# One-core encoder layer: queries asked for ahead of the maxima, merged transfers of queries, keys and outputs, later stores of the recurrence

## The chip, the cores and the metric

The kernel runs on one core of a Trainium2 chip. The metric is device time of one execution in microseconds (us), median of several runs. The core has TensorE (PE), VectorE (DVE), ScalarE (ACT), GpSimd (POOL) and SyncE (SP); in this kernel nearly every DMA is issued by SP, in the order in which its program lists them, and 16 DMA engines move the data.

## The reference

One layer of an encoder on two sequences, 512 and 1024 tokens (1536 columns), width 1024:

```
xn = rms_norm(x);  q, k, v, u, g_attn, g_ssm = split(xn @ w_in)
q = rope(rms_norm_per_head(q)); k likewise    # 16 query heads, 4 key/value heads of 64
attn = softmax(q k^T / 8) v, per sequence       # each kv head serves 4 query heads
y = gelu(two-way linear recurrence(u));  ssm = (y @ w_glu_a) * sigmoid(y @ w_glu_b)
x = x + (sigmoid(g_attn) * (attn @ w_attn_proj) + sigmoid(g_ssm) * ssm) @ w_out
x = x + relu(rms_norm(x) @ w_ff1)^2 @ w_ff2
```

## The kernel before

Activations lie with channels on the 128 partitions and tokens along the free dimension; a block is 512 tokens (`BLK`), so there are three. Each stage is a set of programs, one for each engine, which meet in semaphores; the order in each program is written by hand.

**Projection** (about 5 to 300 us). `w_in` is taken in pairs of 128-column tiles, and a pair has 6 rounds (2 tiles x 3 blocks) of 24 matmuls in L65 to L67. The first five pairs are queries and keys: 30 rounds. A round's result holds two heads. VectorE evicts it (L924), and with ScalarE normalises and rotates it. For the rotation neighbouring rows must be swapped: SP does it by two DMAs `p_sw<-p_qn` (L577), VectorE's L894 waits for them, L897 adds. The rotated value is split in a high and a low half of 16 bits (L875 writes the low one), and SP stores them by L582 (`p_r_hi`) and L584 (`p_r_lo`) to `roped_scratch`. TensorE takes the head mean of a round at L1010, from squares of which VectorE's L901 writes a part. VectorE runs the round's operations in the order L924, L894, L897, L886, L889, L875, L901. In every third round SP loads 512 KB of weights (`w_raw`).

**Recurrence and gates** (to about 628 us). It holds eight stores of L1182, arrays of 8x16x128 from 128 rows in SBUF to `inputs_scratch` (303 to 309 us). Close to its end SP loads the first keys (L177), queries (L202 to L204) and values, and TensorE takes the maxima of units 0 and 1 (L1653).

**Attention** (628.5 to about 1000 us). A unit is one query head on one block: 16 units in the short sequence A (`sq is A`, 4 key tiles each), 32 in the long one B (8 tiles each). An iteration `g` is the four units kv = 0 to 3. For each key tile TensorE computes scores in two matmuls, high keys by `q1` (L2095) and low keys with the maxima's row by `q2` (L2096), then one `max_part` (L2064) of the unit two ahead, then outputs (L2041 to L2047) of earlier tiles. `q1` holds high and low half of a query in its 128 rows, `q2` the high half in 64 and the negated maxima in its row 64. VectorE takes the maxima (L1971), SP places them in `q2` (`place_max`, L208). Per unit u, SP (the loop over kv in `attention`) places the maxima of unit u + 2, waits for the scores of u, loads the query of the unit four ahead into its place, stores an output pair in every second unit (`store`, L1808, two DMAs of 64 rows), and does in A what `beside` lists: stores of `y` (L296) for g 0 and 2, high keys of B (L177) for g 1, low keys (L182) for g 2, weights for g 3. In B `last_stage` issues `load_first` for the stage after. Before a unit TensorE waits for the placed maxima, its query (`q_in[kv]`) and the query of the unit two ahead (`q_in[s_ahead]`). The keys of B (`k_first_in[1]`) are waited for two units before B begins.

The arrays of `roped_scratch` are `[2, NQ + NKV, HEAD, TOK]`, the high halves of all heads and then the low ones.

Of the kernel before, what the change touches and what calls it, by code (L numbers as in the profile page):

```python
# [29 lines left out]
P = 128  # L30
# [103 lines left out]
class Middle:  # L134
# [39 lines left out]
    def load_first_keys(self, sp, roped, landed, tok, h0, h1):  # L174

        for rows in (0, HEAD):
            sp.dma_start(self.k1[rows:rows + HEAD, h0:h1, tok],  # L177
                         roped[0, NQ + h0:NQ + h1, :, tok].rearrange("h d n -> d h n")
                         ).then_inc(landed, 16)

    def load_low_keys(self, sp, roped, n, tok, h0, h1):
        sp.dma_start(self.k2[0:HEAD, h0:h1, tok],  # L182
                     roped[1, NQ + h0:NQ + h1, :, tok].rearrange("h d n -> d h n")).then_inc(self.k_in[n], 16)
# [180 lines left out]
def project(nc, block, st, sh, twice, x_t, w_in, gain, ones_d, qk_gain, head_mean_d, tables_d, lam_d, step_d, b_d, c_d, d_d,  # L364
# [11 lines left out]
    with ExitStack() as ctx:  # L376
# [142 lines left out]
        def _(sp):  # L519
# [38 lines left out]
            def place(i, k):  # L558
# [3 lines left out]
                return bass.ds(head * HEAD, P), cols(t % NBLK)  # L562

            rows_of = lambda l: roped[l].rearrange("h d n -> (h d) n")

            def pair(i, behind, own):
                for r in range(6):
# [11 lines left out]
                    if has(i, k, behind, own):  # L579
                        rows, tok = place(i, k)  # L580
# [3 lines left out]
                        sp.dma_start(rows_of(1)[rows, tok], r_lo[:, k % 2]).then_inc(lo_out[k % 2], 16)  # L584
# [471 lines left out]
def gates_and_states(nc, block, st, sh, mid, ps, w_in, proj, mix, roped, lag_d, bw_d, done):  # L1056
# [12 lines left out]
    with ExitStack() as ctx:  # L1069
# [493 lines left out]
        def _(pe):  # L1563
# [76 lines left out]
            def first_unit():  # L1640

                pe.wait_ge(mid.k_head_in, 32)
# [3 lines left out]
            def first_max(u_):  # L1646
                pe.wait_ge(mid.q_in[u_], 48)
# [11 lines left out]
            pe.wait_ge(mid.k_first_in[0], 32)  # L1659
# [13 lines left out]
def attention(nc, block, st, mid, fore, ps, proj, roped, mix_y, mix, mix_t, w_tail):  # L1673
# [7 lines left out]
    with ExitStack() as ctx:  # L1681
# [121 lines left out]
        def _(sp):  # L1803
            def store(pair, t, head, blk):

                sp.wait_ge(moved, pair + 2)
                for half in range(2):
                    sp.dma_start(mix[head + NKV * half][:, bass.ds(blk * BLK, BLK)],  # L1808
                                 o[t][half * HEAD:(half + 1) * HEAD]).then_inc(stored[t], 16)
# [18 lines left out]
            def last_stage(g, kv):  # L1828

                if g == 0 and kv == 0:  # L1830
# [3 lines left out]
                    for s in range(2):  # L1834
                        sp.wait_ge(stored[s], 32 * (NQ // 4))
                if g == 0 or kv < 2:
                    fore.load_first(sp, mix_t, kv if g == 0 else 4 + kv)
            for sq in SEQS:
                n_blk = sq.iters // 4
                for bi in range(n_blk):  # L1840
                    blk = sq.blk0 + bi

                    def iteration(g, first_g, last_g):
                        it = g + 4 * bi
                        last = last_g and bi == n_blk - 1
                        for kv in range(NKV):
                            u = sq.u0 + it * 4 + kv
                            if next_seq(sq, last, kv):
# [4 lines left out]
                            elif blk + 1 < NBLK:  # L1853
                                mid.load_q(sp, roped, kv, 4 * kv, blk + 1)
                            before = pairs_before(sq, it, kv) - 1
# [8 lines left out]
                            elif bi == 0 and isinstance(g, int):  # L1864
                                last_stage(g, kv)
# [46 lines left out]
        def _(act):  # L1912
# [10 lines left out]
            def move(pair, t, before):  # L1923

                act.wait_ge(turned, pair + 3)
                if not isinstance(before, int) or before:
                    act.wait_ge(stored[t], 32 * before)
# [124 lines left out]
        def _(pe):  # L2052
# [16 lines left out]
            for n, sq in enumerate(SEQS):  # L2069
# [3 lines left out]
                def iteration(it, last):  # L2073
                    for kv in range(NKV):
# [5 lines left out]
                        pe.wait_ge(nmax_in[kv], n_of(kv) * 16)  # L2080
                        pe.wait_ge(q_in[kv], n_of(kv) * 48)
                        if sq_ahead is not sq and sq_ahead:
                            pe.wait_ge(k_first_in[1], 32 * NKV)
                        if sq_ahead:
                            pe.wait_ge(q_in[s_ahead], n_of(kv + 2) * 48)
                        for kt in range(sq.n):
# [8 lines left out]
                            pe.matmul(out, k1[:, kv, keys], q1[kv][:], start=True, stop=False)  # L2095
                            pe.matmul(out, k2[:, kv, keys], q2[kv][:], start=False,  # L2096
# [1264 lines left out]
```

## Time and profile before

| what | us |
|---|---|
| median of three runs | 2325.09 (2324.87 to 2328.51) |
| profiled execution | 2325.24 |
| its span | 2323.5 |
| TensorE busy | 2287.0 (98%) |
| VectorE busy | 1809.7 (78%) |
| ScalarE busy | 1192.4 (51%) |
| GpSimd busy | 1339.1 (58%) |
| granted TensorE clock | 1.00 |

The span is the profiled execution from the first instruction to the last. "Busy" is the time an engine executes; matmuls overlap one another, so TensorE's figure says how often it had work and not how fast the work went. "Idle before" in a row is time in which an engine had nothing to do and the releaser is what ended that. "To landing" is the time from a DMA's issue to its last byte. SP's own rows show the issuing and not the moving.

### The profile page before, as it was taken

The page shows a single profiled execution, that of the slowest core. Times are in us where ns is not written, and L with a number is a line of the kernel's source. Part 1 is how long each engine was busy: PE and PEld are TensorE (multiplying, and loading weights), DVE is VectorE, ACT ScalarE, POOL GpSimd, SP SyncE. Part 2 cuts the span into 40 slices and gives each one's busy share as a digit, 9 for nine tenths or more (in the row PEclk, how much of TensorE's full clock was granted, in tenths as well). Part 3 has the DMA queues.
Part 4 walks back from the last instruction along what each step waited for, and adds up shares of the span by engine and source line. Part 5 has one row for each costly group of instructions (what it writes and reads, how often), then busy time and mean ns, then how long its engine had stood idle before and what let it go on. Part 6 is the DMA issues. An engine that isn't in the chain of part 4 may idle for free.

```text
span 2323.5 us, 43966 instructions
## 1 busy us (share of the span) xinstructions
PE 2287.0 (98%) x14871; PEld 2000.0 (86%) x14871; DVE 1809.7 (78%) x2613; ACT 1192.4 (51%) x1980; POOL 1339.1 (58%) x1113
## 2 busy tenths in 40 slices
PE   8999999999989999999999999999999999999999
PEld 6888888888756666688888889999999999999999
DVE  6888578989878777867676698888888967777776
ACT  7556121121367777844444456555557465555563
POOL 0002864646457777744444446777777877667765
PEclk9999999999999999999999999999999999999999
DMA  5333344443333121165566654333333532222222
GB/s 195 114 125 119 116 122 110 116 123 108 109 89 101 47 60 37 39 205 177 185 201 200 212 176 136 97 97 97 97 98 106 191 128 73 73 73 73 73 73 91
DMA packets 173145, 271.01 MB, mean 117 GB/s; under 512 B 36529, under 2 KB 91057, under 8 KB 172849
## 3 DMA queue, kind: packets, MB, share of 16 engines
q1 hardware_dynamic: 172400, 268.62, 37.2%
q8 instruction: 90, 1.47, 0.3%
q14 instruction: 79, 0.64, 0.1%
q10 hardware_dynamic: 576, 0.27, 0.0%
HBM read 201.13 MB, written 57.67 MB: 111 GB/s over the span
## 4 chain that ended last, share of the span: by engine, by line
PE 89%; DVE 3%; SPq 3%; DMA 2%; ACT 2%; issue 1%; POOL 1%; ACTq 0%; DVEq 0%; POOLq 0%
PE banks L65 9%; PE banks L67 9%; PE banks L66 9%; PE banks L3237 6%; PE banks L3239 6%; PE banks L3240 6%; PE banks L3213 6%; PE banks L3215 6%; PE banks L3216 6%; PE p_acc L65 3%; PE p_acc L66 3%; PE p_acc L67 3%; PE banks L2095 3%; PE banks L2096 3%; PE banks L2064 2%; PE banks L2043 1%
## 5 line engine op out<-in xcount | busy, mean ns | idle before, releaser
L2707 POOL TENSOR_TENSOR t_wlo<-f_sums,t_whi 128x512 fp32r<-128x512 f32 x256 | 360.4, 1410 | 156.7 <-ACT t_whi L2738 156.7
L2995 DVE TENSOR_TENSOR f_x<-banks,f_x 128x384 f32<-128x384 f32 x448 | 245.1, 553 | 94.8 <-PE banks L3240 94.4
L1892 POOL TENSOR_TENSOR a_plo<-a_p 128x512 f16<-128x512 f32 x236 | 248.0, 1059 | 101.4 <-ACT a_p L1938 96.9
L2693 POOL TENSOR_TENSOR t_wlo<-t_wraw,t_whi 128x1024 fp32r<-128x1024 f32 x67 | 164.6, 2457 | 218.8 <-ACT t_whi L2723 218.8
L1938 ACT ACTIVATE a_p<-banks,s_scales 128x512 f32<-128x512 f32 x320 | 248.4, 778 | 82.2 <-PE banks L2096 56.9
L2738 ACT ACTIVATE t_whi<-f_sums 128x512 fp32r<-128x512 f32 x256 | 161.7, 632 | 230.9 <-PE banks L3240 147.1
L3213 PE MATMUL banks<-block,t_whi 128*128 128x384 f32 x720 | 241.7, 336 | 2.6 <-ACT stage L2852 1.5
L3216 PE MATMUL banks<-block,t_wlo 128*128 128x384 f32 x720 | 240.6, 334 | 0.0
L3215 PE MATMUL banks<-block,t_whi 128*128 128x384 f32 x704 | 235.3, 334 | 0.0
L1971 DVE TENSOR_REDUCE stage<-banks 128x1 f16<-128x1024 f32 (+1 forms) x184 | 191.0, 1058 | 43.9 <-PE banks L2064 42.9
L3237 PE MATMUL banks<-block,t_whi 128*128 128x384 f32 x608 | 203.4, 334 | 1.8 <-DVE f_x L2995 1.8
L3240 PE MATMUL banks<-block,t_wlo 128*128 128x384 f32 x608 | 203.1, 334 | 0.0
L3239 PE MATMUL banks<-block,t_whi 128*128 128x384 f32 x572 | 191.1, 334 | 0.0
L2723 ACT ACTIVATE t_whi<-t_wraw 128x1024 fp32r<-128x1024 f32 x71 | 75.4, 1061 | 209.5 <-PE banks L67 206.8
L2707 POOL TENSOR_TENSOR t_wlo<-a_quotient,t_whi 128x512 fp32r<-128x512 f32 x96 | 145.8, 1520 | 64.2 <-ACT t_whi L2738 64.2
L2707 POOL TENSOR_TENSOR t_wlo<-t_wraw,t_whi 128x512 fp32r<-128x512 f32 x96 | 148.9, 1551 | 43.3 <-ACT t_whi L2738 43.3
L65 PE MATMUL p_acc<-block,w_hi 128*128 128x512 f32 x384 | 152.4, 397 | 9.7 <-DVE block L808 9.7
L1310 ACT ACTIVATE s_gate<-banks 128x512 f32<-128x512 f32 x48 | 28.8, 600 | 248.4 <-PE banks L67 144.7
L65 PE MATMUL banks<-block,w_hi 128*128 128x512 f32 x384 | 151.8, 395 | 0.3 <-ACT s_gate L1310 0.3
L65 PE MATMUL banks<-block,t_whi 128*128 128x512 f32 x384 | 150.5, 392 | 0.4 <-DVE t_x L3092 0.3
L66 PE MATMUL p_acc<-block,w_hi 128*128 128x512 f32 x384 | 150.6, 392 | 0.0
L67 PE MATMUL p_acc<-block,w_lo 128*128 128x512 f32 x384 | 150.5, 392 | 0.0
(428 smaller groups left out, 6840.0 us busy)
## 6 DMA issues: line engine op xcount, KB each, us to landing
t_wraw<-w_tail_t SPq DMA_DIRECT2D x136, 512.0 KB, 4.0
a_quotient<-w_tail_t SPq DMA_DIRECT2D x64, 512.0 KB, 3.8
w_raw<-w_in_t SPq DMA_DIRECT2D x31, 512.0 KB, 3.8
proj_scratch<-s_gate SPq DMA_DIRECT2D x48, 256.0 KB, 2.1
t_graw<-proj_scratch SPq DMA_DIRECT2D x24, 512.0 KB, 3.7
block<-roped_scratch SPq DMA_DIRECT2D x146, 64.0 KB, 2.2
p_sw<-p_qn SPq DMA_DIRECT2D x60, 128.0 KB, 2.1
mix_scratch<-a_quotient SPq DMA_DIRECT2D x48, 128.0 KB, 2.4
```

The lines of the kernel that those rows point to most:

```text
L65: pe.matmul(out, whi, xhi, start=start, stop=False)
L66: pe.matmul(out, whi, xlo, start=False, stop=False)
L67: return pe.matmul(out, wlo, xhi, start=False, stop=stop)
L1892: pool.tensor_tensor(p_lo[s][:], p32[s][:], p_hi[s], ALU.subtract).then_inc(plo_pool, 1)
L1938: act.activation(p32[kt % QKP][:], ps[:, ST_BANK + kt % 2], ACT.Exp, bias=mid.p_top, scale=mid.score_scale).then_inc(exp_done, 1)
L2707: pool.tensor_tensor(weights_of(t, ring_lo[t % 4]), source(t), f32(weights_of(t, ring_hi[t % 4])), ALU.subtract).then_inc(lo_pool.sem, 1)
L3213: pe.matmul(out, ring_hi[s][:, k], x_hi, start=fresh and k == 0, stop=False, skip_group_check=True)
L3215: pe.matmul(out, ring_hi[s][:, k], x_lo, start=False, stop=False, skip_group_check=True)
L3216: mm = pe.matmul(out, ring_lo[s][:, k], x_hi, start=False, stop=last, skip_group_check=True)
L3237: pe.matmul(out, ring_hi[s][:, k], x_hi, start=d in (0, 1, 5) and r == 0, stop=False, skip_group_check=True)
L3239: pe.matmul(out, ring_hi[s][:, k], x_lo, start=False, stop=False, skip_group_check=True)
L3240: mm = pe.matmul(out, ring_lo[s][:, k], x_hi, start=False, stop=r == 1, skip_group_check=True)
```

## The change

- `roped_scratch` becomes `[NQ + NKV, 2, HEAD, TOK]`, high and low half of a head beside each other. The 60 stores of a round's two heads (now L579 and L581) become arrays 2x64x512 in the scratch, from 128 rows of SBUF.
- `load_q` is two DMAs in place of three: 128 rows into `q1`, 64 into `q2`.
- `load_first_keys` is one DMA for each kv head, which reads the same 64 rows twice (source 2x64xn, destination 128 rows). For A there are four of them in place of four of other shape, for B four in place of eight.
- An output pair is stored by one DMA 2x64x512 in place of two of 64x512 (24 of them, the last in the stage after the attention).
- In A, SP waits for the scores, loads the query and then places the maxima; in B the order stays. TensorE's wait for the maxima stands between the two score matmuls of the first key tile, and that for `q_in[s_ahead]` ahead of the first `max_part`.
- The last stores of `y` move from A (g 0 and 2) to the first block of B (g 0 and 3), and `last_stage` to the first iteration of B's second block.
- The semaphore counts follow the numbers of DMAs.

```diff
     def load_first_keys(self, sp, roped, landed, tok, h0, h1):
-        for rows in (0, HEAD):
-            sp.dma_start(self.k1[rows:rows + HEAD, h0:h1, tok],
-                         roped[0, NQ + h0:NQ + h1, :, tok].rearrange("h d n -> d h n")
+        for h in range(h0, h1):
+            sp.dma_start(self.k1[:, h, tok],
+                         roped[NQ + h, 0, :, tok].unsqueeze(0).broadcast_to([2, HEAD, tok.stop - tok.start])
                          ).then_inc(landed, 16)
...
-        hi, lo = roped[0][head][:, tok], roped[1][head][:, tok]
-        sp.dma_start(self.q1[kv][0:HEAD], hi).then_inc(self.q_in[kv], 16)
-        sp.dma_start(self.q1[kv][HEAD:P], lo).then_inc(self.q_in[kv], 16)
-        sp.dma_start(self.q2[kv][0:HEAD], hi).then_inc(self.q_in[kv], 16)
+        both = roped[head].rearrange("t d n -> (t d) n")
+        sp.dma_start(self.q1[kv], both[:, tok]).then_inc(self.q_in[kv], 16)
+        sp.dma_start(self.q2[kv][0:HEAD], both[0:HEAD, tok]).then_inc(self.q_in[kv], 16)
...
-                        sp.dma_start(rows_of(0)[rows, tok], r_hi[:, k % 2]).then_inc(hi_out[k % 2], 16)
+                        sp.dma_start(roped[heads, 0, :, tok], r_hi[:, k % 2]).then_inc(hi_out[k % 2], 16)
...
-                for half in range(2):
-                    sp.dma_start(mix[head + NKV * half][:, bass.ds(blk * BLK, BLK)],
-                                 o[t][half * HEAD:(half + 1) * HEAD]).then_inc(stored[t], 16)
+                sp.dma_start(mix[bass.ds(head, 2, NKV), :, bass.ds(blk * BLK, BLK)],
+                             o[t][:]).then_inc(stored[t], 16)
...
-                if g % 2 == 0:
-                    store_outputs(sp, mix_y, last_y, slice(GROUPS - BATCH, GROUPS), st.y, (2 * g + kv,))
...
+                if g in (0, 3):
+                    store_outputs(sp, mix_y, last_y, slice(GROUPS - BATCH, GROUPS), st.y, (kv + (4 if g else 0),))
...
-                            if next_seq(sq, last, kv):
+                            if sq is B and next_seq(sq, last, kv):
                                 mid.place_max(sp, u + 2, (kv + 2) % 4)
                             sp.wait_ge(scored, sq.s0 + sq.n * (it * 4 + kv + 1))
...
+                            if sq is A:
+                                mid.place_max(sp, u + 2, (kv + 2) % 4)
```

How the instructions stand on SP in one round of the projection, before (names in brackets are semaphores; the rows named ISA only wait):

```order
L577 DMA p_sw<-p_qn 64x512 [waits p1_qn_ready]
L577 DMA p_sw<-p_qn 64x512
L582 ISA [waits p1_hi_ready]
L582 DMA roped_scratch<-p_r_hi 128x512
L584 ISA [waits p1_lo_ready]
L584 DMA roped_scratch<-p_r_lo 128x512
```

and with the change:

```order
L574 DMA p_sw<-p_qn 64x512 [waits p1_qn_ready]
L574 DMA p_sw<-p_qn 64x512
L579 ISA [waits p1_hi_ready]
L579 DMA roped_scratch<-p_r_hi 2x64x512
L581 ISA [waits p1_lo_ready]
L581 DMA roped_scratch<-p_r_lo 2x64x512
```

Nothing moved here; the two stores have another shape.

On SP in the short sequence, from one unit's placing of the maxima to the next but one, before (`block` are the arrays of queries and keys, `stage` the maxima, `a_quotient` the output pair):

```order
L208 DMA block<-stage 1x128x4 [waits a_max_found]
L202 DMA block<-roped_scratch 64x512 [waits a_scored]
L203 DMA block<-roped_scratch 64x512
L204 DMA block<-roped_scratch 64x512
L1808 DMA mix_scratch<-a_quotient 64x512 [waits a_moved]
L1808 DMA mix_scratch<-a_quotient 64x512
L177 DMA block<-roped_scratch 64x1024 [waits a_v_turned]
L177 DMA block<-roped_scratch 64x1024
L208 DMA block<-stage 1x128x4 [waits a_max_found]
```

and with the change:

```order
L202 DMA block<-roped_scratch 128x512 [waits a_scored]
L203 DMA block<-roped_scratch 64x512
L207 DMA block<-stage 1x128x4 [waits a_max_found]
L1804 DMA mix_scratch<-a_quotient 2x64x512 [waits a_moved]
L177 DMA block<-roped_scratch 128x1x1024 [waits a_v_turned]
L202 DMA block<-roped_scratch 128x512 [waits a_scored]
L203 DMA block<-roped_scratch 64x512
L207 DMA block<-stage 1x128x4 [waits a_max_found]
```

The placing moved behind the query's loads, and each group of two or three DMAs is one or two. The destination of L177 is what the row prints; its source is 2x64x1024.

On TensorE at the start of a unit of the short sequence, before:

```order
L2095 MATMUL banks<-block 128x512 [waits a_q_in1,a_exp_done,a_q_in3,a_nmax_in3]
L2096 MATMUL banks<-block 128x512
L2064 MATMUL banks<-block 128x512 [waits a_max_found]
L2041 MATMUL banks<-a_v,a_p 128x65 [waits a_exp_done]
L2043 MATMUL banks<-a_v,a_p 128x64
```

and with the change:

```order
L2095 MATMUL banks<-block 128x512 [waits a_exp_done,a_q_in3]
L2098 MATMUL banks<-block 128x512 [waits a_nmax_in3]
L2067 MATMUL banks<-block 128x512 [waits a_max_found,a_q_in1]
L2044 MATMUL banks<-a_v,a_p 128x65 [waits a_exp_done]
L2046 MATMUL banks<-a_v,a_p 128x64
```

The wait for the maxima went one matmul down, that for the query of the unit two ahead two matmuls.

## Rows read from the trace of the kernel before

**Rows 1.** Page: busy us of each engine, share, instructions

```profile
PE 2287.0 (98%) x14871; PEld 2000.0 (86%) x14871; DVE 1809.7 (78%) x2613; ACT 1192.4 (51%) x1980; POOL 1339.1 (58%) x1113
```

**Rows 2.** Waits, TensorE: engine line, releaser: us in total, times, longest

```profile
PE banks L2095 <- DMA block<-roped_scratch: 13.3, 12, 2.0
...
PE p_acc L65 <- DVE block L808: 9.7, 2, 8.8
```

**Rows 3.** Stretches: us; PE, PEld, DVE, ACT, POOL busy; clock; DMA share; GB/s

```profile
66.00:234.00 168.00, 168.00 (x736) 137.98 (x735) 144.56 (x228) 98.57 (x156) 16.16 (x37) 1.00 0.37 122
628.50:716.80 88.30, 73.29 (x980) 48.71 (x979) 67.39 (x116) 58.18 (x78) 50.63 (x49) 1.00 0.38 100
716.80:785.00 68.20, 68.20 (x998) 45.89 (x999) 54.15 (x66) 53.69 (x71) 53.32 (x54) 1.00 0.28 74
0.00:20.00 20.00, 11.24 (x42) 9.20 (x43) 12.52 (x21) 13.54 (x21) 0.47 (x6) 1.00 0.92 341
```

**Rows 4.** Timeline of TensorE (start us, us), first head mean of two rounds

```profile
96.63 0.39 PE L1010 MATMUL p_mean<-p_sq_hi,p_hmean 128*128 128x512 f32 x1
...
102.58 0.39 PE L1010 MATMUL p_mean<-p_sq_hi,p_hmean 128*128 128x512 f32 x1
```

**Rows 5.** Timeline of SP and VectorE in such a round; L894's idle (us, times)

```profile
93.98 1.11 SPq L577 DMA_DIRECT2D p_sw<-p_qn  x2
95.14 0.58 SPq L582 DMA_DIRECT2D roped_scratch<-p_r_hi  x1
...
95.20 0.69 DVE L901 TENSOR_TENSOR p_sq_lo<-p_sw,p_sq_hi 128x512 fp32r<-128x512 f32 x1
...
  DMA p_sw<-p_qn: 4.0, 5
```

**Rows 6.** DMA issues: count, KB each, median us to landing

```profile
block<-roped_scratch SPq DMA_DIRECT2D x146, 64.0 KB, 2.2
p_sw<-p_qn SPq DMA_DIRECT2D x60, 128.0 KB, 2.1
mix_scratch<-a_quotient SPq DMA_DIRECT2D x48, 128.0 KB, 2.4
...
roped_scratch<-p_r_hi SPq DMA_DIRECT2D x30, 128.0 KB, 1.9
...
w_raw<-w_in_t SPq DMA_DIRECT2D x31, 512.0 KB, 3.8
```

**Rows 7.** DMA in 307.2 to 310.3 (L1182 alone), then 85.6 to 86.6

```profile
DMA packets 942, 0.45 MB, mean 146 GB/s; under 512 B 58, under 2 KB 942, under 8 KB 942
...
q1 hardware_dynamic: 942, 0.45, 50.1%
...
DMA packets 287, 0.26 MB, mean 261 GB/s; under 512 B 32, under 2 KB 287, under 8 KB 287
...
q1 hardware_dynamic: 287, 0.26, 78.5%
```

**Rows 8.** Timeline of TensorE: first matmuls of three units, short sequence

```profile
652.67 0.39 PE L2095 MATMUL banks<-block 128*128 128x512 f16 x1 [1.97 <-DMA block<-roped_scratch]
...
657.78 0.39 PE L2095 MATMUL banks<-block 128*128 128x512 f16 x1 [0.91 <-DMA block<-roped_scratch]
...
663.53 0.39 PE L2095 MATMUL banks<-block 128*128 128x512 f16 x1 [1.09 <-DMA block<-roped_scratch]
```

**Rows 9.** Timeline of SP (start us, us of issuing) in such a unit

```profile
658.18 0.53 SPq L208 DMA_DIRECT2D block<-stage  x1
658.75 0.60 SPq L202 DMA_DIRECT2D block<-roped_scratch  x1
...
660.03 0.60 SPq L204 DMA_DIRECT2D block<-roped_scratch  x1
```

**Rows 10.** Timelines before the attention: first keys, and maxima of unit 1

```profile
612.71 1.19 SPq L177 DMA_DIRECT2D block<-roped_scratch  x2
...
624.93 1.03 PE L1653 MATMUL banks<-block 128*128 128x512 f16 x4
```

More of the change, by code:

```diff
@@ L561, in place @@
                 head = 4 * i + (2 * (t // NBLK) - (4 if k < 0 else 0))
-                return bass.ds(head * HEAD, P), cols(t % NBLK)
-            rows_of = lambda l: roped[l].rearrange("h d n -> (h d) n")
+                return bass.ds(head, 2), cols(t % NBLK)
             def pair(i, behind, own):
@@ L579, in pair @@
                     if has(i, k, behind, own):
-                        rows, tok = place(i, k)
+                        heads, tok = place(i, k)
                         sp.wait_ge(hi_ready, 6 * i + (k + 1))
-                        sp.dma_start(rows_of(0)[rows, tok], r_hi[:, k % 2]).then_inc(hi_out[k % 2], 16)
+                        sp.dma_start(roped[heads, 0, :, tok], r_hi[:, k % 2]).then_inc(hi_out[k % 2], 16)
                         sp.wait_ge(lo_ready, 6 * i + (k + 1))
-                        sp.dma_start(rows_of(1)[rows, tok], r_lo[:, k % 2]).then_inc(lo_out[k % 2], 16)
+                        sp.dma_start(roped[heads, 1, :, tok], r_lo[:, k % 2]).then_inc(lo_out[k % 2], 16)
                 if behind and not own:
@@ L1826, in beside, with outputs_out, last_stage @@
                     fore.load_w(sp, w_tail, kv)
-            def last_stage(g, kv):
-                if g == 0 and kv == 0:
+            def outputs_out(g, kv):
+                if g in (0, 3):
+                    store_outputs(sp, mix_y, last_y, slice(GROUPS - BATCH, GROUPS), st.y, (kv + (4 if g else 0),))
+            def last_stage(kv):
+                if kv == 0:
                     sp.wait_ge(pv_done, QKP + B.s0)
@@ L1834, in last_stage @@
                     for s in range(2):
-                        sp.wait_ge(stored[s], 32 * (NQ // 4))
-                if g == 0 or kv < 2:
-                    fore.load_first(sp, mix_t, kv if g == 0 else 4 + kv)
+                        sp.wait_ge(stored[s], 16 * (NQ // 4))
+                for c in (kv, 4 + kv)[:2 if kv < 2 else 1]:
+                    fore.load_first(sp, mix_t, c)
             for sq in SEQS:
@@ L1864, in iteration @@
                             elif bi == 0 and isinstance(g, int):
-                                last_stage(g, kv)
+                                outputs_out(g, kv)
+                            elif bi == 1 and isinstance(g, int) and g == 0:
+                                last_stage(kv)
                     iteration(0, True, False)
@@ L1926, in move @@
                 if not isinstance(before, int) or before:
-                    act.wait_ge(stored[t], 32 * before)
+                    act.wait_ge(stored[t], 16 * before)
                 act.activation(o[t][:], ps[:, O_BANK + 1], ACT.Copy, scale=mid.v_unscale[:, t:t + 1]).then_inc(moved, 1)
@@ L2502, in last_store @@
                 sp.dma_start(ones[:], ones_d).then_inc(const_in, 16)
-                for half in range(2):
-                    sp.dma_start(mix[0:8].rearrange("t p n -> (t p) n").rearrange("(h d) n -> h d n", d=HEAD)
-                                 [NQ - 1 - NKV * (1 - half)][:, TOK - BLK:TOK],
-                                 fore.o[t_last][half * HEAD:(half + 1) * HEAD]).then_inc(st.attention[t_last], 16)
+                sp.dma_start(mix[0:8].rearrange("t p n -> (t p) n").rearrange("(h d) n -> h d n", d=HEAD)
+                             [bass.ds(NQ - 1 - NKV, 2, NKV), :, TOK - BLK:TOK],
+                             fore.o[t_last][:]).then_inc(st.attention[t_last], 16)
             def mix_chunk(b, c):
@@ L2622, in _ @@
                     for s in range(2):
-                        sp.wait_ge(st.attention[s], 32 * (NQ * NBLK // 4))
+                        sp.wait_ge(st.attention[s], 16 * (NQ * NBLK // 4))
                     mix_chunk(b + 1, 0)
@@ L2766, in _ @@
                         act.wait_ge(fore.turned, LAST_PAIR + 3)
-                        act.wait_ge(st.attention[t_last], 32 * (LAST_PAIR // 2))
+                        act.wait_ge(st.attention[t_last], 16 * (LAST_PAIR // 2))
                         act.activation(fore.o[t_last], ps[:, LAST_BANK], ACT.Copy,
```

21 lines of the change are left out of this document (11 added, 10 removed).

## Prediction

> **What bounds the kernel now.** I read the page's engine line first: TensorE is busy for 2287.0 of 2323.5 us [rows 1]. So only what adds idle time to TensorE, or takes it away, moves the end. Next the list of waits: its largest TensorE entries are 13.3 us in 12 waits of the first score matmul of a unit (L2095) for queries, and 9.7 us of L65 at the start [rows 2]. Then the table by stretch: in the projection's rotated rounds (66 to 234 us) TensorE works 168.00 of 168.00 us; in the short sequence (628.5 to 716.8) 73.29 of 88.30, so 15.0 us are idle there and 13.3 of them are the waits for queries; in the long one (716.8 to 785) 68.20 of 68.20 [rows 3]. The granted clock is 1.00 of 2.4 GHz in all of them, so it carries no term. The projection and the short sequence are what the change can move, one by loss and one by either.
>
> **Part 1, queries first: -13.3 us.** In the short sequence SP issues the placing of the maxima at 658.18, and only then three query loads, the last at 660.03 [rows 9]. The placing is 1.3 us behind the end of the unit before (657.78 less its 0.91 of idle is 656.87 [rows 8]) since it waits for maxima; the queries wait behind it. The same pattern a unit earlier ends in 0.91 us of idle on TensorE, another in 1.09, another in 1.97 [rows 8]. With queries first, two issues of 0.6 us begin with the scores' end, so the last is out 1.2 us after it instead of 3.8 (660.63 less 656.87) [rows 8, 9]; landed 2.2 us later [rows 6] it is 3.4 us after the unit's end, and a unit without its idle takes 4.20 (652.67 to 656.87) or 4.66 us (657.78 to 662.44) [rows 8]. The wait for them has moved further down too. All 13.3 us go, if the queues are free. The maxima now leave at about 1.3 us or just behind and have more than two thirds of the unit; placing costs nothing, while covered by a unit of 4.2 us; without cover it would cost its landing.
>
> **Part 2, how wide a transfer runs.** Here is the choice that decides the sign. Eight stores of L1182 are arrays 8x16x128, outermost extent 8, one side of 128 rows. While they are in flight the queue occupies 50.1% of the 16 engines, that is 8 of them, at 146 GB/s [rows 7]: 18.2 GB/s for each busy engine. A mixed stretch of 128-row transfers keeps 78.5% of them busy at 261 GB/s [rows 7], 20.8 GB/s for each, and the start 92% at 341 GB/s [rows 3], 23.2 GB/s for each. So eight outer rows kept eight engines, and each at about the speed it has in a wide transfer (their rows are 512 bytes, half as long). I take it that the outermost extent is the number of engines, and read the change's 2x64x512 stores as two engines. No row of before shows an extent of 2; the ends are 2 engines and 16.
> The Trainium skill, page "DMA: Bandwidth & Descriptors", section "Why a DMA increments its semaphore by 16 and not by 1", says that a transfer uses the largest number of engines up to 16 that divides the slowest dimension (other than 1) of both sides. The trace agrees at 8 (50.1% [rows 7]); for 2x64x512 against 128 rows it gives 2, which speaks against this change and would give my forecast's sum, where a width of 16 would give 2312.
>
> **Part 3, stores of the rotated heads: +26 us.** Sixty 128 KB stores (30 rounds, high and low) become 2x64x512. Each puts 64 KB on each of two engines: at 20.8 GB/s 3.15 us, at 23.2 GB/s 2.8; I take 2.95, between them, as its 1 KB rows are those of the stretch at 20.8 and the faster stretch is the busier one. Everything else shares the two: a round's swap, 2 x 128 KB in 16 parts at 23.2 GB/s, 0.7 us; a third of 512 KB of weights in 16 parts, 0.47 us [rows 6]. The two engines need 2 x 2.95 + 0.70 + 0.47 = 7.07 us per round, and a round is 5.95 us now (96.63 to 102.58 [rows 4]). The backlog grows by 1.1 us a round. The swap transfer goes through the same queue: issued 93.98 with the next stores at 95.14 [rows 5]. VectorE's L894 waits for it, already 4.0 us in 5 cases [rows 5]; behind L894 on VectorE stand the rest of the rotation, the evictions, and L901, which TensorE's head mean needs. What is spare first is VectorE's lead: L901 of a round ends at 95.89 (95.20 + 0.69) and the head mean that needs it is the one at 102.58, not the one at 96.63 [rows 4, 5]: 6.7 us. So over 29 intervals (7.07 - 5.95) x 29 - 6.7 = 25.8 us. With 2.8 us per store (6.77 a round) it is 17, with 3.15 (7.47) 37.
>
> **Part 4, keys ahead of the attention: +2.5 us.** The first keys of the short sequence become four 128 KB loads with source 2x64x512, on two engines 2.95 us each, 11.8 us in sum, from 612.71 on. TensorE's first maxima of unit 1 start at 624.93 and need all four [rows 10]: 12.2 us, less a landing delay of about 2.2 [rows 6]. So 0 to 5 us, middle 2.5.
>
> **Part 5, keys and outputs in the short sequence: +22 us.** In its second iteration four loads of 256 KB (2x64x1024) and about three output stores of 256 KB (2x64x512, four bytes) go over the same two engines: 128 KB on each at 23.2 GB/s is 5.65 us. Sum 4 x 5.65 + 3 x 5.65 + 4 x 0.53 for the queries (192 KB in 16 parts) = 41.7 us. The keys themselves are not needed before the last iteration, but each query load behind them has a share on these two engines and lands when they are through. The five units over which this work is issued and its last query is wanted take TensorE 5 x 4.43 = 22 us (4.43 is the mean of 4.20 and 4.66 [rows 8]), and a query load has some 3 us to spare: 17 us are waited. The other five stores delay a query load each by what one of 5.65 us is longer than the lead and the remaining unit, 1 us: 5. Together 22, ends 13.3 (what is gained returns, stores hidden) and 30. Part 1 and part 5 give +9, 0 to 17. (A half of an output, 128 KB on all engines, lands in 2.4 us now [rows 6].)
>
> **Part 6, at nothing.** The last y stores leave the short sequence for the long one, where a unit lasts twice as long and the engines are 28% busy [rows 3]: cover is the long unit; uncovered they cost SP's 1.06 us for each pair. First loads of the last stage move one block later with half of the long sequence before their use. Fewer issues on SP cost and gain nothing: TensorE waits for landings. Merged output stores in the long sequence are 5.65 us in two units of some 8.5 us. The semaphore counts have no price.
>
> **Sum** against the profiled execution, 2325.24 us (span 2323.5 and 1.7 around it; the median is 2325.09): +25.8 + 2.5 - 13.3 + 22 = +37, so 2362.5 us. Its ends: 17 + 0 + 0 gives 2342, 37 + 5 + 17 gives 2384.
>
> **Rivals.**
> A, the other side: transfers spread over all engines as the old forms do. For: L582's 128 KB land in 1.9 us now [rows 6], and only an extent of 8 is seen narrow. Against: 50.1% [rows 7]. Then a store costs 0.35 us of every engine and only part 1 is left: 2325.24 - 13.3 = 2312. It decides at a width: a round fits if 2 x s + 1.17 is below 5.95, s below 2.4 us, which is 2.5 engines; from three engines on the projection loses nothing, from four the short sequence keeps most of its gain.
> B, the projection absorbs it. For: 6.7 us of lead, and transfers whose rows go out faster than 23.2 GB/s; a store of 2.35 us would hide. Against: 18.2 and 20.8 are the rates of the nearest rows [rows 7]. Then parts 1, 4 and 5 alone: 2325.24 + 11.5 = 2337.
> C, the swap waits in series: VectorE's work of a round (144.56 of 168 us [rows 3], 5.12 of 5.95) plus one store of 2.95 in front of its swap, 8.07 us a round: 61.5 - 6.7 = 55, and 2325.24 + 55 + 11.5 = 2392. For: L894 waits for the swap and nothing else of the round can pass it. Against: stores follow the swap by 1.2 us and have most of a round [rows 5].
> D, the change doesn't do what it says: the maxima get late in place of the queries and return the 13.3 us with wide transfers, 2325.
>
> **Chances.** Forecast 0.74, A 0.10, B 0.08, C 0.06, D 0.02. Predicted is the forecast's 2362.5. The range, 2336 to 2393, takes in B, C and the forecast's own ends; A is outside. About 0.2% (4.65 us) is what a measurement of this kernel can tell from no change: faster 0.10 (A), same 0.02 (D), slower 0.88.
>
> **What would show it.** Right: the landing of the rotated stores rises from 1.9 us to 4 and more; the share of busy engines in the projection falls or stays at 0.37 while VectorE waits for the swap in most rounds; head means stand 7.07 us apart; TensorE has waits between 60 and 300 us, where it has none now; key loads land in 6 us or more; TensorE waits in the units of the short sequence's second iteration, and less than 1 us in the first unit. A: stores land near 2 us and the 13.3 us are gone. B: the projection's 168 us unchanged. C: 8 us between head means. D: waits at the second score matmul. The forecast is wrong from the ground if an array of two outer rows keeps more than two engines busy.

## The result and the profile after

| kernel | median us | ratio to before (95%) |
|---|---|---|
| before | 2325.89 | 1 |
| changed | 2373.85 (2371.60 to 2375.64) | 1.0204 (1.0186 to 1.0222) |

The change makes the kernel 48 us slower; 2362.5 was forecast, with a range to 2393. The median of before is that of four runs here. The profiled execution of the changed kernel took 2371.60 us, with a span of 2369.8, so 46.3 us more than the span of before.

Where they went is read by stretches. The stretches of the changed kernel begin and end at the same matmuls as those of before in [rows 3], to within half a microsecond, so each is its counterpart, moved by what was lost ahead of it (the second one, 640 to 649.6, holds the first maxima). Columns as there: us; PE, PEld, DVE, ACT, POOL busy; clock; DMA share; GB/s.

```profile
66.60:248.00 181.40, 172.84 (x738) 138.40 (x737) 137.86 (x212) 95.28 (x152) 10.92 (x26) 0.99 0.32 106
640.00:649.60 9.60, 6.26 (x31) 5.07 (x30) 2.63 (x6) 1.93 (x2) 3.69 (x2) 0.82 0.91 287
649.60:762.40 112.80, 81.64 (x980) 52.90 (x979) 66.63 (x114) 58.03 (x78) 49.86 (x47) 0.86 0.22 66
762.40:830.60 68.20, 68.20 (x1002) 45.89 (x999) 54.52 (x67) 53.81 (x72) 53.70 (x55) 1.00 0.18 46
```

The projection's stretch is longer and TensorE idles in it for the first time. The short sequence takes 112.8 us in place of 88.3: 31.2 us idle instead of 15.0 (+16.2), and 8.3 us more of busy time at a mean clock of 0.86 instead of 1.00. So about a third of the 24.5 us lost there comes with a clock that was granted only at its lower level (1.2 GHz) for parts of it. The trace bears that out: the stretches at the lower level hold some 19 us of TensorE's busy time there, and at half the clock about half of it, 9.6 us, is the price (an estimate). The long sequence is unchanged to the hundredth.

The waits of TensorE and of VectorE's addition of the swapped rows (columns: us in total, times, longest), beside [rows 2] and the last row of [rows 5]:

```profile
DVE p_sw L891 <- DMA p_sw<-p_qn: 39.3, 21, 3.3
...
PE banks L2098 <- DMA block<-stage: 29.5, 7, 9.1
...
PE p_acc L65 <- DVE block L805: 10.1, 2, 8.7
...
PE p_mean L1007 <- ACT p_head_rs L688: 6.8, 4, 2.3
...
PE p_acc L65 <- issue: 4.1, 2, 2.6
...
PE banks L1650 <- DMA block<-roped_scratch: 3.3, 1, 3.3
```

L891 is L894 of before: 4.0 us in 5 waits became 39.3 in 21. The 13.3 us of waits for queries (L2095) are gone from the list. In their place the second score matmul (L2098) waits 29.5 us for `block<-stage`, the placed maxima, in only seven units, up to 9.1 us at a time. Three matmuls that are the same in both kernels' order, the last head mean, the first matmul behind the rotated rounds and the first score matmul of the short sequence, in the timelines of TensorE of before and of the changed kernel:

```profile
221.51 0.39 PE L1010 MATMUL p_mean<-p_sq_hi,p_hmean 128*128 128x512 f32 x1
...
243.77 0.39 PE L65 MATMUL p_acc<-block,w_hi 128*128 128x512 f32 x1
...
628.61 0.38 PE L2095 MATMUL banks<-block 128*128 128x512 f16 x1
```

```profile
233.41 0.39 PE L1007 MATMUL p_mean<-p_sq_hi,p_hmean 128*128 128x512 f32 x1
...
260.18 0.47 PE L65 MATMUL p_acc<-block,w_hi 128*128 128x512 f32 x1 [2.58 <-issue]
...
649.70 0.38 PE L2095 MATMUL banks<-block 128*128 128x512 f16 x1
```

11.9 us of the loss stand at the last head mean and 16.4 at the first matmul behind the rotated rounds. From there to the short sequence another 4.7 are added (21.1 at its start), in it 24.5, and behind it 0.7, in sum 46.3.

How VectorE's lead over TensorE is used up is seen at the nineteenth of the thirty rounds: the low half of the squares, and the head mean that needs it, before and with the change.

```profile
146.19 0.69 DVE L901 TENSOR_TENSOR p_sq_lo<-p_sw,p_sq_hi 128x512 fp32r<-128x512 f32 x1 [1.20 <-ACT p_sq_hi L682]
...
156.10 0.39 PE L1010 MATMUL p_mean<-p_sq_hi,p_hmean 128*128 128x512 f32 x1
```

```profile
159.83 0.69 DVE L898 TENSOR_TENSOR p_sq_lo<-p_sw,p_sq_hi 128x512 fp32r<-128x512 f32 x1
...
161.46 0.47 PE L1007 MATMUL p_mean<-p_sq_hi,p_hmean 128*128 128x512 f32 x1 [2.34 <-ACT p_head_rs L688]
```

The squares were ready 9.2 us ahead (146.88 to 156.10) and are now ready 0.9 us ahead (160.52 to 161.46), and TensorE waits. The last 4.5 us of the projection's loss come behind the last head mean, where L65 waits 1.52 us at 241.02 and 2.58 at 260.18. VectorE ends the low part of the weights, `w_lo`, 0.1 us before each (240.92 and 260.08); it stands in VectorE's list behind L891:

```profile
239.65 1.27 DVE L798 TENSOR_TENSOR w_lo<-w_raw,w_hi 128x1024 fp32r<-128x1024 f32 x1
...
258.81 1.27 DVE L798 TENSOR_TENSOR w_lo<-w_raw,w_hi 128x1024 fp32r<-128x1024 f32 x1 [0.25 <-ACT w_hi L611]
```

How one long wait comes about, in the timelines of SP (start us, us of issuing) and of TensorE:

```profile
679.86 0.58 SPq L1804 DMA_DIRECT2D mix_scratch<-a_quotient  x1
680.48 0.55 SPq L177 DMA_DIRECT2D block<-roped_scratch  x1
681.08 4.30 SPq L202 DMA_DIRECT2D block<-roped_scratch  x1
685.42 0.53 SPq L203 DMA_DIRECT2D block<-roped_scratch  x1
685.99 0.59 SPq L207 DMA_DIRECT2D block<-stage  x1
```

```profile
685.24 0.38 PE L2095 MATMUL banks<-block 128*128 128x512 f16 x1
694.74 0.61 PE L2098 MATMUL banks<-block 128*128 128x512 f16 x1 [9.12 <-DMA block<-stage]
```

An output store and a key load are issued one behind the other. The next query load then holds SP itself for 4.30 us where an issue mostly takes 0.33 to 0.60, so the maxima leave late, at 685.99. In the trace's semaphore events 14 of the 16 parts of the placing land by 687.98 and the last two only at 693.68 and 694.69, behind the narrow transfers. TensorE has begun the unit with its first matmul and stops before the second. So of its 9.12 us of idle time some 2.4 (685.62 to 687.98) are there even for the fourteen parts, and 6.7 come by the last two. When it goes on, a matmul takes 0.61 us and no longer 0.38: after the stop the clock is at its lower level, as the stretch behind it shows.

```profile
694.70:698.70 4.00, 3.96 (x28) 2.68 (x28) 1.39 (x2) 1.66 (x3) 1.04 (x1) 0.50 0.15 55
```

DMA issues (count, KB each, us to landing; the narrow stores show no landing at all), beside [rows 6]:

```profile
block<-roped_scratch SPq DMA_DIRECT2D x5, 256.0 KB, 8.4
...
p_sw<-p_qn SPq DMA_DIRECT2D x60, 128.0 KB, 3.0
```

The 8.4 us is no landing of a narrow load: of the five loads of 256 KB only the one by L182, the low keys, which both kernels have, shows a landing (639.93 to 648.35; 4.87 us before). For the narrow ones the semaphore events tell: the two parts of the key load issued at 680.48 land at 692.93 and 693.74, 12 to 13 us later.

### The profile page after: what moved, and what is told of

Read it like the earlier page. It is cut to its first block, busy times and chain, and to the rows that moved or that the text cites. A ratio compares the mean times of both kernels' runs of the same rounds, so it can differ in the third digit from the quotient of the medians.

```text
span 2369.8 us, 43807 instructions
## 1 busy us (share of the span) xinstructions
PE 2301.9 (97%) x14871; PEld 2005.2 (85%) x14871; DVE 1811.5 (76%) x2613; ACT 1191.2 (50%) x1980; POOL 1338.7 (56%) x1113
## 4 chain that ended last, share of the span: by engine, by line
PE 81%; DMA 7%; DVE 5%; issue 2%; ACT 2%; SPq 2%; POOL 0%; DVEq 0%; ACTq 0%
PE banks L65 9%; PE banks L66 9%; PE banks L67 9%; PE banks L3240 6%; PE banks L3242 6%; PE banks L3243 6%; PE banks L3216 6%; PE banks L3218 6%; PE banks L3219 6%; DMA p_sw<-p_qn 4%; PE banks L2098 3%; PE banks L2067 3%; PE banks L2095 3%; DMA block<-stage 2%; PE banks L2046 2%
## 5 line engine op out<-in xcount | busy, mean ns | idle before, releaser
L65 PE MATMUL p_acc<-block,w_hi 128*128 128x512 f32 x384 | 153.9, 401 | 14.5 <-DVE block L805 10.1
L2098 PE MATMUL banks<-block 128*128 128x512 f16 x320 | 123.5, 386 | 29.5 <-DMA block<-stage 29.5
L65 PE MATMUL banks<-block,w_hi 128*128 128x512 f32 x384 | 151.8, 395 | 0.0
```

Of the source, the lines that this page charges most:

```text
L65: pe.matmul(out, whi, xhi, start=start, stop=False)
```

## The experiments

Two theories stood at the start. **N**: each transfer whose outermost extent is 2 runs on two engines, and everything behind it waits; without that the change is a gain. **M**: the new order on SP is what makes the placed maxima late, as the changed kernel's list of waits might suggest. All kernels below are edits of the changed one, most of them of `wide_all`.

### All transfers wide

```diff
-                        sp.dma_start(roped[heads, 0, :, tok], r_hi[:, k % 2]).then_inc(hi_out[k % 2], 16)
+                        for h in range(2):
+                            sp.dma_start(roped[head + h, 0][:, tok],
+                                         r_hi[h * HEAD:(h + 1) * HEAD, k % 2]).then_inc(hi_out[k % 2], 16)
...
-                sp.dma_start(mix[bass.ds(head, 2, NKV), :, bass.ds(blk * BLK, BLK)],
-                             o[t][:]).then_inc(stored[t], 16)
+                for half in range(2):
+                    sp.dma_start(mix[head + NKV * half][:, bass.ds(blk * BLK, BLK)],
+                                 o[t][half * HEAD:(half + 1) * HEAD]).then_inc(stored[t], 16)
```

and the keys by the two DMAs of before, out of the new layout.

> The changed kernel with every transfer of outermost extent 2 issued as DMAs of 64 rows instead: the rotated stores as two 64x512, keys in the old two DMAs per call, outputs as two halves. Order, waits, merged queries and moved y stores stay. Theory N (narrow transfers make the whole loss): only the gain of the queries is left, 2325.9 - 13.3 = 2312.6 us, and no wait of the second score matmul for placed maxima. Rival M (the placing of the maxima behind the queries is late by itself, and the 29.5 us for which the changed kernel waits for it come from the order): these waits stay, 2325.9 - 13.3 + 29.5 = 2342 us. Rival S (the shorter list of SP or the layout matters): between 2318 and 2330.

It took 2311.39 us (ratio 0.9942, 0.9925 to 0.9959). M is refuted and N holds: the whole difference of 62 us to the changed kernel lies in the width. Its short sequence and projection:

```profile
66.00:234.00 168.00, 168.00 (x737) 137.95 (x736) 144.65 (x227) 97.96 (x156) 16.16 (x36) 1.00 0.41 122
628.50:704.70 76.20, 72.20 (x978) 47.61 (x976) 65.22 (x114) 58.02 (x78) 50.46 (x48) 1.00 0.37 102
```

TensorE is busy all 168.00 us again, and the short sequence takes 76.2 us, 12.1 less than in [rows 3]. VectorE still waits 10.1 us in 10 waits for the swapped rows, more than the 4.0 of before, and TensorE does not notice it. This version beats both kernels, the one before by 0.6%. A second measurement of the same kernel:

> The kernel with all transfers wide once more, in more rounds: its distance to the kernels with the old order (2314.8) and with y stores in the short sequence (2314.5) is 3 us, which the first measurement alone can't tell from the difference of two chips. If the order and the y stores count, 2310 to 2312.5 us; if they don't, its time lies between, at 2313 to 2315 us.

gave 2312.18 us, ratio 0.9942 (0.9928 to 0.9955). That lies in the range for the case that the order and the y stores count, but only 0.8 us from the other one; the two kernels meant are further down.

### One group narrow at a time

Each of the next three keeps one of the three edits out.

> The kernel with all transfers wide, except the 60 stores of rotated heads, which keep the form 2x64x512. Theory N: the loss of the projection alone is added, which the two traces put at 16.4 us up to the last rounds of the projection (243.77 against 260.18 us for the same matmul): 2312.6 + 16.4 = 2329 us. Rival M: 2342 whatever the stores are.

> The kernel with all transfers wide, except the eight loads of high keys (source 2x64xn). Theory N: 4 us more before the attention and in the short sequence the waits in the units of its second iteration, where four loads of 5.65 us stand against units of 4.4: about 4 x 1.3 + what outputs do not add any more, together 8 to 20 us: 2325 to 2337 us. Waits are at the second score matmul, for maxima placed behind the keys. Rival M: 2342.

> The kernel with all transfers wide, except the 24 merged output stores 2x64x512. Theory N: a store stands 5.65 us on two engines, the placing of the maxima of the next unit queues behind it, a unit takes 4.4 us; 1 to 2 us in each of seven stores of the short sequence, 2320 to 2327 us, and nothing in the long sequence, whose units last twice as long. Rival M: 2342.

| narrow in | us | more than all wide | ratio to before (95%) |
|---|---|---|---|
| none | 2311.39 | | 0.9942 (0.9925 to 0.9959) |
| rotated heads (60 stores) | 2329.76 | 18.4 | 1.0018 (1.0009 to 1.0028) |
| high keys (8 loads) | 2328.45 | 17.1 | 1.0012 (1.0003 to 1.0022) |
| outputs (24 stores) | 2342.97 | 31.6 | 1.0076 (1.0059 to 1.0093) |
| all three (the change) | 2373.85 | 62.5 | 1.0204 (1.0186 to 1.0222) |

The three sum to 67.1, close to 62.5, so they overlap little. The heads came as expected, the keys too. By the traces against that of the wide kernel, the heads cost 16.1 us, all of it ahead of the short sequence, the keys 6.6 ahead of it and 10.9 in it, the outputs 28.3 in it; what is left is within the 2.7 us by which the part behind the attention differs between the traces of kernels that do the same there. The outputs cost more than the 9 to 16 us expected. Their profile says why; first the waits of the kernel with narrow outputs, then those of the one with narrow keys:

```profile
PE banks L2102 <- DMA block<-stage: 21.3, 7, 4.3
```

```profile
PE banks L2103 <- DMA block<-stage: 9.3, 3, 4.9
PE banks L1654 <- DMA block<-roped_scratch: 3.5, 1, 3.5
```

```profile
629.10:733.80 104.70, 81.49 (x980) 52.58 (x979) 66.69 (x114) 58.59 (x78) 50.65 (x48) 0.90 0.25 75
```

Six of the seven output stores issued within the short sequence make one unit wait for its maxima, the first 1.9 us and the other five 3.3 to 4.3 us; a seventh wait, of 0.8, stands where the wide kernel has one of 0.3. That is 21.3 us of idle time, against 1.8 with all wide. The last line above is the short sequence of the kernel with narrow outputs: TensorE is busy for 81.5 us of it and not for 72.2, at a mean clock of 0.90. So of its 28.5 us some 19 are idle time and 9 are busy time that fits the clock; that is an estimate. One of the waits, timeline of SP, then the chain of waits (start us, us, what) and TensorE:

```profile
659.82 0.57 SPq L1808 DMA_DIRECT2D mix_scratch<-a_quotient  x1
...
662.81 0.60 SPq L207 DMA_DIRECT2D block<-stage  x1
```

```profile
662.05 0.76 DVE stage L1978 x2
662.81 6.99 DMA block<-stage
```

```profile
669.85 0.39 PE L2102 MATMUL banks<-block 128*128 128x512 f16 x1 [4.27 <-DMA block<-stage]
```

VectorE has the maxima at 662.81, and the placing goes out at once. In the usual 1.9 us it would land at 664.7, and TensorE wants it at 665.6 (669.85 less 4.27). Spare are 0.9 us. But the store issued 3 us before holds two engines. In the trace's semaphore events 14 of the 16 parts of the placing land by 665.75, the last two at 669.41 and 669.80; the store's two parts land at 667.71 and 668.40, so 128 KB on one engine took some 7 us from the first packet at 661.0. This is the narrow transfer seen directly: fourteen engines deliver about when TensorE wants the maxima, two are 4 us late.

The Trainium skill, page "DMA: Bandwidth & Descriptors", section "Why a DMA increments its semaphore by 16 and not by 1", says that only the engines that a DMA uses post a completion, as many as the largest number up to 16 that divides the slowest dimension of both sides. The trace agrees: two completions at 667.71 and 668.40 for 2x64x512.

### Where the price of width begins

> The kernel with all transfers wide, except the 30 stores of the high halves (2x64x512, its semaphore count raised by 32); low halves stay two DMAs of 64 rows. Theory N with two engines as a throughput bound: they have 2.95 + 0.35 + 1.17 = 4.5 us of work in a round of 5.95 us, so no time is lost: 2311 us, against 2329.8 with both narrow. Rival L (each narrow store delays the swap behind it, whatever the sum of the work): half of the 18.4 us stays, 2320 us.

```diff
-                        for h in range(2):
-                            sp.dma_start(roped[head + h, 0][:, tok],
-                                         r_hi[h * HEAD:(h + 1) * HEAD, k % 2]).then_inc(hi_out[k % 2], 16)
+                        sp.dma_start(roped[bass.ds(head, 2), 0, :, tok], r_hi[:, k % 2]).then_inc(hi_out[k % 2], 32)
```

It took 2312.14 us (0.9947, 0.9931 to 0.9964), and TensorE is busy 168.00 of the projection's 168.00 us. Thirty narrow stores cost nothing, sixty cost 18.4 us. So in the projection a narrow store has no price of its own, and rival L is refuted for the high halves. It fits a sum: what two engines must move in a round decides. The low halves alone were not tested.

In the kernel with narrow heads only, VectorE's L891 shows the pace (timeline; the value in brackets is its wait for the swap):

```profile
196.12 0.69 DVE L891 TENSOR_TENSOR p_sw<-p_sw,slot 128x512 f32<-128x512 f32 x1 [3.06 <-DMA p_sw<-p_qn]
202.27 0.68 DVE L891 TENSOR_TENSOR p_sw<-p_sw,slot 128x512 f32<-128x512 f32 x1
208.31 0.69 DVE L891 TENSOR_TENSOR p_sw<-p_sw,slot 128x512 f32<-128x512 f32 x1 [1.37 <-DMA p_sw<-p_qn]
216.11 0.69 DVE L891 TENSOR_TENSOR p_sw<-p_sw,slot 128x512 f32<-128x512 f32 x1 [3.05 <-DMA p_sw<-p_qn]
```

Three rounds take 20.0 us (196.12 to 216.11), 6.67 each, and the long wait comes once in three rounds, behind the load of the weights. From 76.3 to 236.0 us the mean is the same to 0.02.

> The kernel with all transfers wide, except the output stores of the long sequence and those that write blocks 1 and 2 (2x64x512); those of the short sequence stay two halves. Theory N: a unit of the long sequence lasts about 9 us and the placed maxima have more than half of it to spare, so 7 us on two engines hide: 2311 us, and the whole 31.6 us of the kernel with narrow outputs come from the short sequence. Rival L: these 15 stores delay the placing as the others do, up to 4 us each: up to 2340 us.

```diff
+                if blk:
+                    sp.dma_start(mix[bass.ds(head, 2, NKV), :, bass.ds(blk * BLK, BLK)],
+                                 o[t][:]).then_inc(stored[t], 32)
+                    return
```

2311.88 us (0.9945, 0.9929 to 0.9962): in units of the long sequence the same stores hide. So the 31.6 us come from those of the short one.

> The kernel with all transfers wide, except half of the bytes of each output store of the short sequence: columns 0 to 255 as one DMA 2x64x256, the rest as two DMAs of 64 rows. Whole narrow stores made the second score matmul wait 3.5 to 4.5 us, seven times, for placed maxima, which are issued 3 us behind the store. Theory Q (the placing has its last two parts on the same two engines and waits for the store to leave them): half the bytes leave 3.3 us earlier, waits shrink to about 1 us each, 2311.4 + 7 x 1 + some loss of clock = 2318 to 2322 us. Rival F (an extent of 2 has a fixed price, whatever the size): 2343 as with whole stores.

```diff
...
+                sp.dma_start(mix[bass.ds(head, 2, NKV), :, 0:BLK // 2], o[t][:, 0:BLK // 2]).then_inc(stored[t], 16)
                 for half in range(2):
-                    sp.dma_start(mix[head + NKV * half][:, bass.ds(blk * BLK, BLK)],
-                                 o[t][half * HEAD:(half + 1) * HEAD]).then_inc(stored[t], 16)
+                    sp.dma_start(mix[head + NKV * half][:, BLK // 2:BLK],
+                                 o[t][half * HEAD:(half + 1) * HEAD, BLK // 2:BLK]).then_inc(stored[t], 16)
```

The stores of the other blocks stay wide. It took 2319.29 us (0.9977, 0.9966 to 0.9987), with the waits

```profile
PE banks L2109 <- DMA block<-stage: 7.3, 6, 2.3
```

Half the bytes took the cost from 31.6 to 7.9 us, a quarter. That is what a queue gives whose time is waited only as far as it exceeds a small reserve. A fixed price for an extent of 2, rival F, is refuted.

### What the order is worth

> The changed kernel as it is (all merged transfers on two engines), with one edit: in the short sequence SP places the maxima ahead of the query loads, as before the change. Theory Q (the placing waits for what stands before it on the two engines, a whole store or key load issued 3 us or more earlier): it leaves only 0.3 us earlier and still stands behind them, 2370 to 2378 us, and the waits stay at the second score matmul or pass to the first for queries. Rival M (the new order is what makes the placing late): 15 to 29 us come back, 2345 to 2359 us.

```diff
-                            if sq is B and next_seq(sq, last, kv):
+                            if next_seq(sq, last, kv):
                                 mid.place_max(sp, u + 2, (kv + 2) % 4)
...
-                            if sq is A:
-                                mid.place_max(sp, u + 2, (kv + 2) % 4)
```

2372.39 us (1.0199, 1.0179 to 1.0219), the same as the changed kernel. Its waits are

```profile
PE banks L2096 <- DMA block<-stage: 25.7, 7, 8.3
```

so M falls a second time: with the placing ahead of the queries it is as late. Here it is the placing's own issue that holds SP, for up to 3.69 us.

> The kernel with all transfers wide and its maxima placed ahead of the queries in the short sequence, as before the change (waits of TensorE stay at their new places, queries stay two DMAs). Theory O (the order brings the gain): queries leave 1.3 us later and most of the 13.3 us return: 2320 to 2325 us. Rival P (the later waits of TensorE and the missing third DMA bring it): 2312 us. Between them: one DMA less (0.65 us) and a wait 0.4 us later take away about 1 us of each of twelve waits whose mean was 1.1, so I expect 2311 to 2315, P.

This kernel has all transfers wide and the old order. It took 2314.79 us (0.9956, 0.9940 to 0.9973). P was nearer than O. In its short sequence 2.7 us of waits for queries are back, now before the first `max_part`:

```profile
PE banks L2070 <- DMA block<-roped_scratch: 2.7, 5, 0.8
```

> The kernel with all transfers wide, maxima placed ahead of the queries, and TensorE's waits back at the start of the unit; what is left of the change in the short sequence are the two query loads in place of three. With new waits and old order it took 2314.8 us, with everything of the old form 2325. Theory W (the later waits take about 0.4 us of each of twelve): 2318 to 2320 us. Rival P (the missing third load is nearly all of it): 2315 us.

2319.60 us (0.9975, 0.9964 to 0.9986), with

```profile
PE banks L2101 <- DMA block<-roped_scratch: 6.0, 6, 1.5
```

That is W's figure: by the medians TensorE's later waits are worth 4.8 us.

> The kernel with all transfers wide, with the last y stores back in the short sequence (iterations 0 and 2, two DMAs in a unit). SP is not on the path and issues them behind the placing, but two issues of 0.5 us each stand ahead of the next unit's queries: theory of no price: 2311.4 us. Rival: they delay the queries or the placing, whose spare time is about 0.5 to 1 us, in eight units: up to 2317 us.

```diff
+                if g % 2 == 0:
+                    store_outputs(sp, mix_y, last_y, slice(GROUPS - BATCH, GROUPS), st.y, (2 * g + kv,))
...
-                                outputs_out(g, kv)
+                                pass
```

2314.46 us (0.9952, 0.9935 to 0.9969), waits for the placed maxima 2.1 us in 5 instead of 1.8 in 3. The difference to 2312.18 is 2.3 us, and the intervals of the ratios overlap; so by the times a price of the early y stores is not settled, and neither is one of the order alone. The traces say more, as they show the short sequence by itself, from its first score matmul to the first of the long one (starts in the timelines, us):

| kernel | from | to | length |
|---|---|---|---|
| before | 628.61 | 716.79 | 88.2 |
| all wide | 628.39 | 704.67 | 76.3 |
| all wide, second measurement | 628.40 | 704.30 | 75.9 |
| all wide, maxima placed first | 628.42 | 707.57 | 79.2 |
| and old waits | 628.50 | 710.76 | 82.3 |
| all wide, y stores early | 628.57 | 705.47 | 76.9 |

Kernels that do the same in it (all wide twice, narrow heads, narrow high halves, narrow outputs of the long sequence) lie between 75.5 and 76.3. So the order is worth about 3 us there and the later waits another 3, while the 0.6 to 1.4 us of the early y stores are hardly clear of that spread. The 5.9 us between the kernel with old order and old waits and the kernel before lie in what those two still differ in, among it the query's two loads in place of three, the place of the y stores and the layout. They were not taken apart further. Queries first with nothing else changed was not run, so how much the order would bring alone is open.

## Why the prediction was right, and where it was not

**The main step held.** That an outermost extent of 2 means two engines was read off the eight stores of L1182 ([rows 7]) and decided the sign. The kernel with all transfers wide took 2311.39 us where rival A gave 2312 for exactly that case, and the landings show two late parts of sixteen.

**Part 1, -13.3 us, held** in size with wide transfers: 2325.2 to 2311.4 is 13.8, and the short sequence lost 12.1 us. Its cause was told too simply, and that the size came out is in part luck. The prediction gave all of it to the order, "queries first". Taken back one after the other, the order is worth some 3 us, the later waits 3 to 5, and about 6 came with edits that the prediction gave no price.

**Part 3, +26 us, was too large:** 16.4 us by the aligned matmuls, 18.4 by the experiment (16.1 in its trace). Three of its terms were off. The round is 6.67 us in place of 7.07; what makes it so was not tested. The lead of 6.7 us was read early in the projection, and it grows: 9.2 us in the nineteenth round, of which the change leaves 0.9. With 6.67 the formula gives (6.67 - 5.95) x 29 - 6.7 = 14.2 us for the last head mean, and with the 8.3 us of lead that were used 12.6, where 11.9 were measured. And the path over the head mean was not the only one: another 4.5 us came behind it by `w_lo`, which also stands behind the swap on VectorE and which the prediction had at nothing. The mechanism (two engines as a throughput bound, the swap as the waiter) held: 39.3 us of waits for the swap, and one narrow store a round was free at a computed 4.5 us of work.

**Part 4, +2.5 us, held in mechanism**: one wait of 3.3 us for the keys, +4.7 us in all, at a mean clock of 0.82 in that stretch. With only the keys narrow 6.6 us are lost there, above the part's end of 5.

**Parts 1 and 5 failed in who waits, and in size.** "The maxima now leave at about 1.3 us or just behind and have more than two thirds of the unit; placing costs nothing" is the step that failed. The placing has a landing of 1.9 us within those two thirds, and what remains was 0.9 us, the smallest reserve on the two engines. The prediction let the queries wait (a reserve of 3 us), so it counted 1 us for each of the five other output stores; in the kernel with narrow outputs five stores cost 3.3 to 4.3 us of waiting each. The short sequence pays 112.8 - 76.2 = 36.6 us for its narrow transfers and not 22, above the upper end of 30. 9.4 us of that are busy time (81.6 against 72.2) that goes with the clock, a term that the prediction left out because the clock was 1.00 everywhere before: it did not ask what new idle time of several us would do to it.

**Rivals.** A fell with the landings on two engines. B (the projection absorbs it) fell with +18.4 for narrow heads. C, the swap in series, fell with 6.67 us a round where it asked for 8.07. What none of them had, SP itself held while it issues, occurs in the short sequence (3.67 to 4.30 us, four times). D, late maxima in place of late queries, was there only together with narrow transfers: in the wide kernel the waits for maxima are 1.8 us.

So 2362.5 stands against 2373.85 us with two errors of opposite sign: the projection 7 to 9 us too dear, the short sequence some 16 us too cheap (24.5 against +9). That the total came within 12 us is in part luck. (Its printed terms add up to 2362.2.)

## What to carry to other kernels

Before two DMAs are merged into one, look at the outermost extent of both sides of the merged array: here two 64-row transfers on sixteen engines became one on two, and three such merges turned a gain of 14 us into a loss of 48. A transfer that is narrow and long costs nothing where its engines have time (30 stores, or those beside long units) and its whole excess where a small transfer with a short reserve queues behind it on the same engines; so look for the smallest reserve, here a 1 KB placing with 0.9 us, and not for the largest transfer. And where new waits of some us on TensorE are expected, count the matmuls behind them at the lower clock.

## What the hardware showed that was not expected

- Four issues of a query load on SP took 4.30, 3.82, 3.67 and 3.77 us, each issued behind a narrow key load with another narrow transfer pending. Mostly an issue takes 0.33 to 0.60 us, and the longest in the short sequence is 1.54 us before and 1.56 with all wide. SP's program stops, not only the transfer. From how much pending work on it does so was not tested.
- A narrow store left two landings of sixteen behind: for one small DMA issued later, fourteen parts landed in 2.9 us and two in 6.6 and 7.0.
- The clock fell to its lower level in or behind idle times of 2.3 to 9.1 us on TensorE, though not with each of them, and the matmuls behind went at 0.61 us instead of 0.38; about a third of the 24.5 us lost in the short sequence is of this kind.
- One engine took some 7 us for 128 KB of such a store where 5.65 were expected from the rate at the start of the kernel; the small parts of other transfers lie between its packets.
